# Up products of a gated feed-forward layer: high weights times high and low tokens in one product

### Which function is being tuned?

```
up   = xn @ w_up                        # 1024 -> 2 x 2816, a gate side and a value side
up   = conv(up, conv_w) + conv_b        # three taps along the tokens, each channel by itself
y    = (gelu(up[gate]) * up[value]) @ w_down      # 2816 -> 1024
x    = x + rms_norm(y) * ffn_post_gain
```

### What was edited?

The high and low parts of the tokens become two views of one tensor, so that one product of 512 columns covers both. Each side of each buffer set has a bank of its own: columns 0 to 255 collect high weights by high tokens and low weights by high tokens, columns 256 to 511 high weights by low tokens. ScalarE copies the second half to `us`, VectorE adds the first half to it, and ScalarE makes the middle tap from `us` in place of the bank. ScalarE makes the first of four weight splits between its copies and its taps; VectorE makes two of its four ahead of the gate and two behind it. Some semaphores of other stages become counted over both layers.

```diff
-        HT_HI = view(parts(HT_AT, KD * T), (T, KD), (1, T))
-        HT_LO = view(parts(HT_AT + KD * T, KD * T), (T, KD), (1, T))
+        HT_HI = view(parts(HT_AT, 2 * KD * T), (T, KD), (1, T))
+        HT_LO = view(parts(HT_AT, 2 * KD * T), (T, KD), (1, T), off=KD * T)
...
+            x_both = [view(parts(HT_AT, 2 * KD * T), (KD * T, 2), (1, T), off=k * T) for k in range(KD)]
+            u_bank = [[bank[4 + 2 * s + side] for side in range(2)] for s in range(2)]
...
-                            last = mm3(bank[4 + s][:, side * T:(side + 1) * T], up_hi[s][u][:, c],
-                                       up_lo[s][u][:, c], HT_HI[:, 4 * half + k, :], HT_LO[:, 4 * half + k, :],
-                                       u % 2 == 0 and k == 0, u % 2 == 1 and k == 3)
+                            to = u_bank[s][side]
+                            mm(view(to[:, :], (T, 2), (1, T)), up_hi[s][u][:, c], x_both[4 * half + k],
+                               start=u % 2 == 0 and k == 0, stop=False, skip_group_check=True)
+                            last = mm(to[:, 0:T], up_lo[s][u][:, c], HT_HI[:, 4 * half + k, :], start=False,
+                                      stop=u % 2 == 1 and k == 3, skip_group_check=True)
...
-                def take_u(s, j, j0):
+                def take_u(s, j, j0, split=None):
                     act.wait_ge(s_("up_used"), j + 2)
                     act.wait_ge(s_("us_free"), j)
-                    nc.scalar.copy(us[s], view(bank[4 + s][:, :], (T, 2), (1, T)))
+                    for side in range(2):
+                        nc.scalar.copy(us[s][:, side, :], u_bank[s][side][:, T:2 * T]).then_inc(s_("low_taken"), 1)
+                    if split:
+                        act_split_up(act, s, *split, 0, 1)
+                    act.wait_ge(s_("u_summed"), j)
                     for side in range(2):
                         w1 = conv[:, j0, 4 * side + 1:4 * side + 2]
                         b1 = conv[:, j0, 4 * side + 3:4 * side + 4]
-                        last = nc.scalar.activation(cc[s][:, side, :], bank[4 + s][:, side * T:(side + 1) * T],
-                                                    ACT.Identity, bias=b1, scale=w1)
-                    last.then_inc(s_("ubank_free"), 1)
+                        last = nc.scalar.activation(cc[s][:, side, :], us[s][:, side, :], ACT.Identity, bias=b1,
+                                                    scale=w1)
+                    last.then_inc(s_("cc_ready"), 1)
+                    if split:
+                        act_split_up(act, s, *split, 1, 4)
...
+                def summed(s, j):
+                    for side in range(2):
+                        dve.wait_ge(s_("low_taken"), j * 2 + (side - 1))
+                        last = nc.vector.tensor_tensor(us[s][:, side, :], u_bank[s][side][:, 0:T], us[s][:, side, :],
+                                                       ALU.add)
+                    last.then_inc(s_("u_summed"), 1)
+                    dve.drain()
+                    dve.sem_inc(s_("ubank_free"), 1)
+
                 def convolve(s, j, j0):
-                    dve.wait_ge(s_("ubank_free"), j + 2)
+                    dve.wait_ge(s_("cc_ready"), j)
...
                 with dve.Fori(0, NF // 2 - 1) as it:
                     for s in range(2):
+                        summed(s, it * 2 + (s + 1))
                         convolve(s, it * 2 + (s + 1), it * 2 + s)
-                        dve_split_up(dve, s, it * 2 + (s + 3))
+                        dve_split_up(dve, s, it * 2 + (s + 3), 0, 2)
                         gated(s, it * 2 + (s + 1))
+                        dve_split_up(dve, s, it * 2 + (s + 3), 2, 4)
                         dve_split_down(dve, 1 - s, it * 2 + (s + 2))
```

More of the change, by code:

```diff
@@ L494, in up @@
                     pe.wait_ge(s_("ubank_free"), j)
+                    mm = nc.tensor.matmul
                     for u in range(4):
@@ L542, in pe, with act_split_up @@
                 last_down(1)
-            def act_split_up(act, s, j, turn):
+            def act_split_up(act, s, j, turn, u0=0, u1=4):
                 act.wait_ge(s_(f"up_loaded{s}"), turn)
                 act.wait_ge(s_("up_used"), j)
-                for u in range(4):
+                for u in range(u0, u1):
                     nc.scalar.copy(up_hi[s][u], up_raw[s][:, u, :]).then_inc(s_("up_hi"), 1)
@@ L556, in act_early @@
             def act_early(act):
-                act.sem_inc(s_("ubank_free"), 2)
                 act_split_up(act, 0, 1, 16)
@@ L580, in act @@
                 act.wait_ge(s_("conv_loaded"), 16)
-                take_u(0, 1, 0)
-                act_split_up(act, 0, 3, 32)
+                take_u(0, 1, 0, (3, 32))
                 with act.Fori(0, NF // 2 - 2) as it:
@@ L586, in act @@
                         act_split_down(act, 1 - s, it * 2 + (s + 2), it * 16 + 16 * (s + 1))
-                        take_u(1 - s, it * 2 + (s + 2), it * 2 + (s + 1))
-                        act_split_up(act, 1 - s, it * 2 + (s + 4), it * 16 + 16 * (s + 2))
+                        take_u(1 - s, it * 2 + (s + 2), it * 2 + (s + 1), (it * 2 + (s + 4), it * 16 + 16 * (s + 2)))
                 for j in range(NF - 4, NF):
@@ L594, in act @@
                     if j + 1 < NF:
-                        take_u(1 - s, j + 2, j + 1)
-                    if j + 3 < NF:
-                        act_split_up(act, 1 - s, j + 4, 16 * ((j + 3) // 2 + 1))
+                        take_u(1 - s, j + 2, j + 1, (j + 4, 16 * ((j + 3) // 2 + 1)) if j + 3 < NF else None)
                     if j == NF - 3:
@@ L603, in act, with dve_split_up @@
                 fill(act, 6, 8)
-            def dve_split_up(dve, s, j):
-                for u in range(4):
+            def dve_split_up(dve, s, j, u0=0, u1=4):
+                for u in range(u0, u1):
                     dve.wait_ge(s_("up_hi"), j * 4 + (u - 3))
@@ L618, in dve_early @@
                 dve.sem_inc(s_("us_free"), 2)
+                dve.sem_inc(s_("ubank_free"), 2)
                 dve_split_up(dve, 0, 1)
@@ L651, in dve @@
                     for s in range(2):
+                        summed(s, it * 2 + (s + 1))
                         convolve(s, it * 2 + (s + 1), it * 2 + s)
-                        dve_split_up(dve, s, it * 2 + (s + 3))
+                        dve_split_up(dve, s, it * 2 + (s + 3), 0, 2)
                         gated(s, it * 2 + (s + 1))
+                        dve_split_up(dve, s, it * 2 + (s + 3), 2, 4)
                         dve_split_down(dve, 1 - s, it * 2 + (s + 2))
+                summed(0, NF - 1)
                 convolve(0, NF - 1, NF - 2)
@@ L658, in dve @@
                 fill(dve, 0, 4)
+                summed(1, NF)
                 convolve(1, NF, NF - 1)
@@ L812, in pool @@
                 def pool(pool):
-                    pool.wait_ge(s_("lat_squares"), 1)
+                    pool.wait_ge(S("lat_squares"), l + 1)
                     nc.gpsimd.tensor_scalar(ssB[:, 0:2], ssB[:, 0:2], 1.0 / 256, EPS, ALU.mult, ALU.add)
@@ L816, in pool @@
                     pool.drain()
-                    nc.gpsimd.tensor_tensor(ssB, ssB, HALF[:, 0:4], ALU.pow).then_inc(s_("lat_rstd"), 1)
+                    nc.gpsimd.tensor_tensor(ssB, ssB, HALF[:, 0:4], ALU.pow).then_inc(S("lat_rstd"), 1)
                     pool.wait_ge(s_("rpb_loaded"), 16)
@@ L822, in pool @@
                                                        ALU.add)
-                    last.then_inc(s_("bias_ready"), 1)
-                    pool.wait_ge(s_("ax_sums"), 1)
+                    last.then_inc(S("bias_ready"), 1)
+                    pool.wait_ge(S("ax_sums"), l + 1)
                     nc.gpsimd.tensor_scalar(ssC[:, :, 0:4], ssC[:, :, 0:4], 1.0, HD * EPS, ALU.mult, ALU.add)
@@ L828, in pool @@
                     pool.drain()
-                    nc.gpsimd.tensor_tensor(ssC, ssC, view(HALF[:, 0:12], (6, NT), (1, 6)), ALU.pow).then_inc(s_("ax_rstd"), 1)
+                    nc.gpsimd.tensor_tensor(ssC, ssC, view(HALF[:, 0:12], (6, NT), (1, 6)), ALU.pow).then_inc(S("ax_rstd"), 1)
                     for h in range(NHD):
@@ L855, in lat_squares @@
                                 act.drain()
-                        last.then_inc(s_("lat_squares"), 1)
+                        last.then_inc(S("lat_squares"), 1)
                     def lat_scaled():
-                        act.wait_ge(s_("lat_rstd"), 1)
+                        act.wait_ge(S("lat_rstd"), l + 1)
                         for t in range(NT):
@@ L925, in act @@
                             act.drain()
-                            nc.scalar.activation(c_in, cqk, ACT.Square).then_inc(s_("ax_squares"), 1)
+                            nc.scalar.activation(c_in, cqk, ACT.Square).then_inc(S("ax_squares"), 1)
                         if c == 4 and k < 4:
@@ L973, in rope_window @@
                              angle("cos_full", 6, 32), angle("sin_full", 6, 32), tmp(t1_at, 6, 32), tmp(t2_at, 6, 32)
```

(20 more changed lines are left out.)

### What did one profiled run look like?

The page is one execution under the profiler, slowest core; times in us unless marked ns, Lnnn a source line. Parts: engine busy times, 40 slices in busy tenths (PEclk is TensorE's granted clock), DMA queues, the critical chain, the costliest instruction groups (busy, mean ns, idle before and its releaser), DMA issues. The chain is left out here.

```text
span 2260.6 us, 29391 instructions
## 1 busy us (share of the span) xinstructions
PE 2026.7 (90%) x8884; PEld 1311.2 (58%) x8884; DVE 1720.3 (76%) x4219; ACT 859.1 (38%) x2116; POOL 685.7 (30%) x641
## 2 busy tenths in 40 slices
PE   8999999999999998899887778799988899778786
PEld 6779987689989664455433333397644454323232
DVE  6767787677777688778787887676887787878875
ACT  6666666676657632111211111177321112111110
POOL 1300001200001034345554445010344455644450
PEclk9999999999999999999999999999999999999999
DMA  6255424355526579999999999865799999999997
GB/s 232 90 208 191 181 107 128 122 199 184 195 92 195 196 294 420 420 420 422 421 421 422 422 422 421 355 199 206 284 420 420 421 421 422 421 422 422 422 422 315
DMA packets 138650, 700.36 MB, mean 310 GB/s; under 512 B 14392, under 2 KB 40248, under 8 KB 66872
## 3 DMA queue, kind: packets, MB, share of 16 engines
q0 software_dynamic: 73728, 536.90, 57.4%
q1 hardware_dynamic: 64824, 162.22, 20.7%
HBM read 698.03 MB, written 1.05 MB: 309 GB/s over the span
## 5 line engine op out<-in xcount | busy, mean ns | idle before, releaser
L2282 PE MATMUL bank<-ARENA 128*128 128x512 f32 x2048 | 989.8, 625 | 185.8 <-PEq L2280 185.0
L2282 PEld LDWEIGHTS bank<-ARENA 128*128 128x128 f32 x2048 | 382.6, 198 | 701.3 <-issue 699.4
L2661 DVE CUSTOM_DVE_ANT_0 ARENA<-ARENA 128x1024 f32<-128x1024 f32 x512 | 626.0, 1223 | 212.6 <-DMA ARENA<-in_uv_rows,ARENA 204.2
L2115 POOL DMA_INDIRECT ARENA<-in_uv_rows,ARENA x512 | 578.6, 1130 | 588.9 <-POOLq L2130 362.9
L157 PE MATMUL bank<-PARTS,PARTS 128*128 128x256 f32 (+6 forms) x1488 | 467.9, 314 | 0.0
L158 PE MATMUL bank<-PARTS,PARTS 128*128 128x256 f32 (+6 forms) x1488 | 467.5, 314 | 0.0
L156 PE MATMUL bank<-PARTS,PARTS 128*128 128x256 f32 (+3 forms) x1424 | 457.1, 321 | 7.3 <-DVE PARTS L645 3.1
L2419 ACT ACTIVATE ARENA<-ARENA 128x1 f32<-128x1 f32 x416 | 82.9, 202 | 871.9 <-DVE ARENA L2661 871.6
L157 PEld LDWEIGHTS bank<-PARTS,PARTS 128*128 128x128 f32 (+2 forms) x1488 | 283.3, 190 | 13.5 <-issue 1.0
L158 PEld LDWEIGHTS bank<-PARTS,PARTS 128*128 128x128 f32 (+2 forms) x1488 | 282.9, 190 | 13.8
L156 PEld LDWEIGHTS bank<-PARTS,PARTS 128*128 128x128 f32 x1424 | 271.3, 191 | 25.6 <-issue 6.5
(11 more groups left out here) (293 smaller groups left out, 2047.8 us busy)
## 6 DMA issues: line engine op xcount, KB each, us to landing
ARENA<-in_w_up_tiles SPq DMA_DIRECT2D x44, 1024.0 KB, 6.7
ARENA<-in_w_down SPq DMA_DIRECT2D x44, 512.0 KB, 3.8
ARENA<-in_w_out SPq DMA_DIRECT2D x32, 512.0 KB, 4.6
ARENA<-in_wq_tiles SPq DMA_DIRECT2D x16, 1024.0 KB, 12.1
ARENA<-in_w_in SPq DMA_DIRECT2D x40, 384.0 KB, 3.9
ARENA<-in_w_in SPq DMA_DIRECT2D x24, 512.0 KB, 9.3
ARENA<-in_w_in SPq DMA_DIRECT2D x40, 256.0 KB, 3.2
ARENA<-in_uv_rows,ARENA POOLq DMA_INDIRECT x512, 17.5
```

The lines of the kernel that those rows point to most:

```text
L2115: nc.gpsimd.indirect_dma_start(out=slot[slot_of[i]], out_offset=None, in_=table[:, :], in_offset=bass.IndirectOffsetOnAxis(ap=number, axis ...
L2282: last = mm(row_banks[t][n][:, :], diag[i], slot[slot_of[i]][:, D + n * 512:D + (n + 1) * 512], start=(c == 0), stop=(c == NPICK - 1), ski ...
L2661: v.tensor_tensor_reduce(u, u, xn[:, t, :], 1.0, 0.0, ALU.mult, ALU.add, to).then_inc(S("dots_ready"), 1)
```

### What were the times without the change?

| what | before |
|---|---|
| median of 3 runs | 2261.38 us (2260.02 to 2263.92) |
| the profiled execution, its time | 2262.48 us |
| the profiled execution, its span | 2260.6 us |
| TensorE busy, share of the span | 90% |
| VectorE busy | 76% |
| ScalarE busy | 38% |

### Did it help?

Slower: a run takes 1.6% more time than it did.

| what | before | after |
|---|---|---|
| median | 2261.60 us (2260.02 to 2263.92, 5 runs) | 2300.72 us (2297.78 to 2302.02, 5 runs) |
| ratio after / before, 95% interval | | 1.0165 (1.0154 to 1.0175) |
| the profiled execution, its time | 2262.48 us | 2302.02 us |
| the profiled execution, its span | 2260.6 us | 2300.2 us |
| TensorE busy | 90% | 88% |

What follows compares the result with a forecast made beforehand. The prediction took the round between VectorE and ScalarE to bound the loop: 7.05 + 1.99 = 9.04 us a block against 8.51, 0.53 us over 44 blocks, 23 us more, giving 2284 us, between 2267 and 2297.

Steps and rivals of the forecast that it cites:

- TensorE sets the pace before: Feed-forward layers of block 1: TensorE bounds the kernel before, one block of the hidden width taking 8.51 us.
- The wide products save 0.01 us each, some 7 us in all: Up products: sixteen pairs of 256 columns become sixteen of 512; TensorE needs about 8.34 us a block, over 44 blocks.
- Additions, taps and two hand-overs enter VectorE's row, which passes TensorE's, and TensorE waits for the gated values: Each feed-forward block: VectorE waits for taps that start after both additions; its row of 9.04 us exceeds TensorE's 8.34.
- 1.99 us enter, the row becomes 9.04 us: VectorE's row per block: 7.05 us of work plus 2 x 0.415 + 0.16 + 2 x 0.418 + 0.16 us.
- the term for the taps: ScalarE's two taps per block, priced at 2 x 0.418 us, a pass over 256 columns in the arena.
- the forecast had 23: Whole loop: 9.04 - 8.51 = 0.53 us lost in each of 44 blocks, 23 us, to 2284 us.
- Splitting the subtractions around the gate shortens nothing: VectorE's row per block: splitting the subtractions only moves work within the row, with no time saved.

### Why was the prediction right in direction and too small?

The main cause: the change put VectorE's two additions ahead of ScalarE's taps and VectorE's convolution behind them, so that VectorE stands idle for 1.49 us in every block with nothing to shrink that time. Its row, 9.20 to 9.31 us a block in the second walk, replaced TensorE's 8.50 us as what sets the pace. With the taps made from the banks ahead of the additions (the middle tap without its low part), and the additions themselves kept, the kernel took 2260.69 us instead of 2300.72, 8.39 us a block. This shows that the wait behind the additions costs, and not the additions as work.

- *TensorE sets the pace before.* Right: it had no wait between 500 and 640 us.
- *The wide products save 0.01 us each, some 7 us in all.* Right in kind and a little large (8.51 less 16 x 0.01 is 8.35 us, not 8.34). With the taps off the round, blocks took 8.39 us for 8.50: 0.11 us, 4.8 us over 44 blocks; from first to last convolution the two walks together took 4.6 us less than before. The Trainium skill (TensorE: Matmul & The Clock Gate, Step-by-step: what each phase is for) says that throughput goes by the number of columns fed in. The trace agrees, with 0.12 us from one product of 256 to the next and 0.23 for 512, so merging two products has little to save.
- *Additions, taps and two hand-overs enter VectorE's row, which passes TensorE's, and TensorE waits for the gated values.* Right: TensorE, which had no such wait, now waits 0.61 us a block for them. With VectorE's down subtractions moved into the wait, all arithmetic kept, blocks without a table load fell to 8.00 us and the kernel to 2275.83 us.
- *1.99 us enter, the row becomes 9.04 us.* This is the step that failed, by size: the term for the taps. From the start of the additions to the convolution it was 2.24 us (577.28 to 579.52): additions 0.75, hand-over (from one engine's end to the other's start) 0.24, taps 1.09, hand-over 0.16. The forecast had 0.83, 0.16, 0.84 and 0.16. The taps were priced by the gelu's 0.418 us; they take a scale and a bias of each channel, and 0.594 us each, of which 0.50 counts between two starts. The row of the kernel before already held the better price: its two taps took 1.03 us. The first hand-over was 0.08 us longer than forecast and the additions 0.08 us shorter, so the 0.25 us that are missing are the taps': 11 us over 44 blocks. The rest of the row takes 7.05 us, as forecast. The additions start 0.09 us ahead of the recorded end of the last subtraction, and 7.05 + 2.24 - 0.09 is the 9.20 us measured.
- The forecast also had no term for the gelu's table load (1.28 us, ahead of the gelu in ScalarE's order). It comes in every second block and now ends late: 9.31 us in the second walk and 9.42 in the first, for 9.20 without it.
- So a block without a load cost 0.70 us more than before and not 0.53, one with it 0.81 or 0.92; with the first and last blocks of the walks it is 33.9 us where the forecast had 23. The remaining 5.7 us lie outside the walks. With the taps off the round, the 2.1 us between the walks shrank to 0.2. The 1.8 us in the first 40 us of the program are no loss of the loop: with the down subtractions moved into the wait, the product that came 1.8 us late there came 0.04 us earlier than before. What makes the rest was not tried.
- *Splitting the subtractions around the gate shortens nothing.* Borne out by the trace, though no run changed it alone: from the start of the convolution to the end of the last subtraction VectorE takes 7.05 us before (566.40 to 572.16 + 1.29) and after (570.32 to 576.08 + 1.29).
- The product's form is not the cause: as two products of 256 columns again the kernel took 2303.41 us. Nor is the weight cast ahead of the taps: put back behind them, the kernel took 2310.77 us, because the gelu's table load then comes later still.

### What carries over to other kernels?

An idle time of an engine is room for new work only if what ends it doesn't wait for that work; draw the round of who waits for whom after the change, and sum it, before counting idle time as free. Where a round between two engines is needed, put independent work of the waiting engine inside it, and see what the next wait behind it would be. Price an instruction by a row with the same kinds of operands, not only the same shape.

### What did the runs show of the hardware?

ScalarE's time for the same 128 x 256 elements is not one number. The groups after, 500 to 640 us (count, busy us, mean ns; idle before):

```profile
L580 ACT ACTIVATE ARENA<-ARENA 128x256 f32<-128x256 f32 x30 | 16.4, 594 | 26.9 <-DVE ARENA L636 26.8
...
L588 ACT ACTIVATE ARENA<-ARENA 128x256 f32<-128x256 f32 x15 | 6.3, 418 | 4.1 <-DVE ARENA L648 4.0
```

The taps, with a scale and a bias for each partition, take 594 ns, the gelu without them 418. The Trainium skill (ScalarE: Activation LUTs, What ACT_TABLE_LOAD costs) gives about 93 ns for each such operand, and as much of overlap between neighbours. The trace agrees within 10 ns: 176 ns for two, and a pair of taps in 1.09 us. The function differs too between these two rows, and no run changed the operands alone.

The table load itself takes 1283 ns in this trace, as the Trainium skill has it in the same section (ScalarE: Activation LUTs, What ACT_TABLE_LOAD costs). The section counts a drain of about 1380 ns on top for every switch. This trace does not show it: the gelu starts 1.30 us after the cast ahead of the load ends (562.41 to 563.71), so the load alone was the price here. Its place in ScalarE's order matters as well: one more cast ahead of it made the whole kernel 8 to 10 us slower.
